# Moving the sample's new retention states ahead of block 0's output projection

### What is the reference?

```python
def retention_chunk(state, q, k, v, log_gamma):
    ...
    cross = jnp.einsum('bnhd,bhde->bnhe', q, state) * q_decay[None, :, :, None]
    k_decay = jnp.exp((L - 1.0 - n)[None, :] * log_gamma[:, None])
    new_state = (jnp.exp(L * log_gamma)[None, :, None, None] * state
                 + jnp.einsum('bmhd,hm,bmhe->bhde', k, k_decay, v))
    return inner + cross, new_state

def mix_output(ro, rg, do, lam_init, w_out):
    B, T = ro.shape[:2]
    ret = head_norm(ro).reshape(B, T, RET_WIDTH) * jax.nn.silu(rg)
    dif = head_norm(do).reshape(B, T, DIFF_WIDTH) * (1.0 - lam_init)
    return jnp.concatenate([ret, dif], axis=-1).astype(w_out.dtype) @ w_out
...
    hp = hp + mix_output(ro, rg, do, lam_init, w_out[l])                              # "mix"
    hp = hp + cross_attend(hp, g_cross[l], w_mq[l], w_mo[l], mk, mv)                  # "mq", "cross", "mo"
    hp = hp + peer_ffn(rms_norm(hp, g_ffn[l]), w_pq[l], sub_keys[l], peer_u[l], peer_v[l])   # "pq", router, experts
```

### What does the change do?

The making of the eight states, with the copy of the sample's retention row, moves from behind the second mq job of block 0 to behind the transposition ("turn") of block 0's mixed rows, ahead of block 0's two mix jobs. The head norm of blocks 1 to 3 moves on VectorE behind block 0's cross norm. The late value tiles are spread anew (none after the first mix job, two after the second, two after the first mq job, three after the second), and the turn of block 1's mixed rows moves behind the second mq job. The gathers of late tiles from the fourth on now wait for the states as well.

```diff
-LATE_FIRST = 5
+LATE_FIRST = 0
...
             xt_block(N_MIX[0], 0)
-            head_sqrt(1, 1, NBLK)
...
                     xt_block(N_EV["cross", b], b)
+                if g == 0:
+                    head_sqrt(1, 1, NBLK)
...
                 if b == 3:
                     head_norm(0, 0, 1, SQ)
-            head_norm(1, 1, NBLK, SQ)
+            state_rows_laid()
+            dve.wait_ge(s["states_loaded"], 16 * DB)
+            for b in range(DB):
+                new_state(b)
+            dve.wait_ge(s["tile_used_pe"], new_states)
+            for h in range(H):
+                last = dve.tensor_copy(RKEY[0:DB, SMP, P * h:P * h + P], PS[32 * h:32 * h + DB, 2, P * h:P * h + P])
+            last.then_inc(s["ret_rows"], 1)
...
                 if g == 0:
+                    head_norm(1, 1, NBLK, SQ)
                     value_sums(LATE)
-                    state_rows_laid()
                     dve.wait_ge(s["tile_used_pe"], ring_values)
...
-                    dve.wait_ge(s["states_loaded"], 16 * DB)
-                    for b in range(DB):
-                        new_state(b)
...
-            jobs("rv", between_rv)
-            mixed_turn(0)
-            xt_ready(N_MIX[0] + 1)
-            jobs("mix0", lambda i: late_values(2))
...
             def new_states_made():
                 pe.wait_ge(s["rqm_ready"], 1)
-                pe.wait_ge(s["mkT_done"], 4)
+                pe.wait_ge(s["xt_done"], N_MIX[0] + 1)
...
+            jobs("rv", between_rv)
+            mixed_turn(0)
+            new_states_made()
+            jobs("mix0", lambda i: late_values(2 * i))
...
                 expert_step(g, ("mq", i))
                 if g == 0 and i == 0:
-                    mixed_turn(1)
+                    late_values(2)
+                    pe.wait_ge(s["ret_rows"], 2 * NB + 1)
                     pe.wait_ge(s["mkr_loaded"], 16)
                     for e in range(4):
-                        if e == 2:
-                            late_values(1)
-                            xt_ready(N_MIX[1] + 1)
...
                 if g == 0 and i == 1:
-                    new_states_made()
-                    late_values(2)
+                    pe.wait_ge(s["mkT_done"], 4)
+                    mixed_turn(1)
+                    late_values(3)
```

More of the change, by code:

```diff
@@ L1568, in _ @@
                 if g == 0:
-                    dve.wait_ge(s["ret_rows"], 2 * NB + 1)
                     sample_half(2, 0, at("t", 2048, 512))
@@ L2053, in _ @@
                     cweigh(DB - 1)
-                if g == 0:
-                    pe.wait_ge(s["ret_rows"], 2 * NB + 1)
                 for b in blocks:
```

### Where does the old version spend its time?

How to read it: one execution, slowest core, us unless ns; L and a number is a source line. 1 busy time by engine, 2 the same in 40 slices (tenths; PEclk the granted TensorE clock), 3 DMA queues, 4 the chain that set the end, 5 groups by cost and what they waited for, 6 DMA issues and landing times.

```text
span 2165.4 us, 17784 instructions
## 1 busy us (share of the span) xinstructions
PE 1454.9 (67%) x6236; PEld 649.0 (30%) x6236; DVE 1341.7 (62%) x2863; ACT 206.0 (10%) x465; POOL 1081.7 (50%) x1126
## 2 busy tenths in 40 slices
PE   6989999888523429999343599992007993005998
PEld 3434455335511214433220134650002220001222
DVE  3888853443898865611789721777999906994101
ACT  3113400011000000011100001110000000000000
POOL 1521102210146656555544445567777777776773
PEclk9999999899766659999655799996558997557999
DMA  7888415985689989999989989999999999999997
GB/s 283 318 310 309 171 66 202 353 309 174 243 337 401 406 350 394 404 363 348 407 335 356 353 330 344 387 358 409 409 409 409 409 409 410 410 411 409 409 409 300
DMA packets 219129, 748.24 MB, mean 346 GB/s; under 512 B 20400, under 2 KB 25264, under 8 KB 208672
## 3 DMA queue, kind: packets, MB, share of 16 engines
q0 software_dynamic: 160368, 616.91, 73.0%
q1 hardware_dynamic: 50480, 121.24, 15.2%
q10 hardware_dynamic: 8192, 8.95, 1.2%
HBM read 736.98 MB, written 10.04 MB: 345 GB/s over the span
## 4 chain that ended last, share of the span: by engine, by line
PE 43%; DMA 23%; DVE 14%; POOL 10%; issue 7%; ACT 1%; SPq 0%; DVEq 0%; ACTq 0%; POOLq 0%
PE ps L1920 18%; DMA arena<-in_peer_u,arena 13%; PE ps L1704 12%; POOL arena L656 10%; DVE arena L1344 7%; DMA arena<-in_peer_v,arena 6%; PE ps L2105 4%; DVE arena L1007 4%; DMA arena<-in_cache_diff_k,arena 2%; PE ps L1808 1%; PE ps L2095 1%; DMA arena<-in_cache_diff_v,arena 1%; PE ps L2118 1%; DMA arena<-in_consts 1%; PE ps L1661 1%
## 5 line engine op out<-in xcount | busy, mean ns | idle before, releaser
L656 POOL DMA_INDIRECT arena<-in_peer_u,arena x520 | 488.1, 939 | 382.0 <-DVE arena L1344 214.5
L1344 DVE CUSTOM_DVE_ANT_0 arena<-arena,ps 128x1024 f32<-128x1024 f32 x512 | 610.6, 1218 | 60.9 <-DMA arena<-in_peer_u,arena 44.9
L656 POOL DMA_INDIRECT arena<-in_peer_v,arena x520 | 495.1, 952 | 283.0 <-PE ps L1920 151.5
L1920 PE MATMUL ps<-arena 128*32 128x512 f32 x2048 | 556.5, 603 | 11.3 <-DMA arena<-in_peer_v,arena 5.8
L1704 PE MATMUL ps<-arena 128*128 128x512 f32 x896 | 413.0, 616 | 7.8 <-ACT arena L709 7.8
L1920 PEld LDWEIGHTS ps<-arena 128*32 128x32 f32 x2048 | 151.5, 110 | 382.1 <-issue 282.2
L1704 PEld LDWEIGHTS ps<-arena 128*128 128x128 f32 x896 | 172.3, 197 | 228.8 <-issue 218.4
L1007 DVE TENSOR_TENSOR arena<-arena 128x256 f32<-128x256 f32 (+11 forms) x299 | 189.1, 667 | 32.4 <-DMA arena<-bias_lines 11.2
L1911 PE MATMUL ps<-arena 128*128 128x128 f32 x4 | 1.5, 374 | 290.7 <-DVE arena L1007 290.7
L1007 DVE TENSOR_TENSOR arena<-arena,ps 128x512 f32<-128x512 f32 (+6 forms) x59 | 48.9, 831 | 224.2 <-PE ps L1704 86.9
L650 POOL DMA_INDIRECT arena<-in_cache_diff_v,arena x32 | 31.2, 975 | 206.3 <-PE ps L1808 183.7
(11 more groups left out here) (231 smaller groups left out, 1206.5 us busy)
## 6 DMA issues: line engine op xcount, KB each, us to landing
arena<-in_w_pq SPq DMA_DIRECT2D x12, 2048.0 KB, 18.1
arena<-in_w_in SPq DMA_DIRECT2D x7, 2048.0 KB, 12.1
arena<-in_w_out SPq DMA_DIRECT2D x6, 2048.0 KB, 14.5
arena<-in_w_mq SPq DMA_DIRECT2D x6, 2048.0 KB, 17.9
arena<-in_w_mo SPq DMA_DIRECT2D x6, 2048.0 KB, 19.6
arena<-in_peer_u,arena POOLq DMA_INDIRECT x520, 10.8
arena<-in_peer_v,arena POOLq DMA_INDIRECT x520, 14.1
arena<-in_cache_mem_k SPq DMA_DIRECT2D x8, 1024.0 KB, 6.9
```

What stands on the lines that cost most here:

```text
L656: return pool.indirect_dma_start(slot, None, table[0], bass.IndirectOffsetOnAxis(idx.bitcast(U32), 0))
L1344: dve.tensor_tensor_reduce(row, row, x_copy(b), 1.0, 0.0, ALU.mult, ALU.add, DOTS[:, k:k + 1]).then_inc(s["u_used"], 1)
L1920: last = pe.matmul(PS[32 * j:32 * j + 32, 6 + half, :], window(n, i, j), row[:, 512 * half:512 * half + 512], start=(n == 0 and i == 0), s ...
```

### How long did it take before?

| what | value |
|---|---|
| time, median of 3 runs | 2168.11 us (2166.53 to 2170.78) |
| the profiled execution: time, span | 2167.25 us, 2165.4 us |
| TensorE matmul busy | 1454.9 us (67%) |
| VectorE busy | 1341.7 us (62%) |
| ScalarE busy | 206.0 us (10%) |
| GpSimd busy | 1081.7 us (50%) |
| DMA | 748.24 MB, mean 346 GB/s |
| chain that ended last | PE 43%, DMA 23%, DVE 14%, POOL 10%, issue 7% |

### Did it help?

Run time stayed within half a per cent, up by 0.26%.

The changed kernel takes 2177.66 us (median of 17 runs, 2172.57 to 2186.16), the kernel before 2171.32 us (17 runs, 2166.53 to 2178.93). The ratio is 1.0026 with a 95% interval of 1.0014 to 1.0039: slower by 0.26%, about 5.6 us.

What follows compares the result with a forecast made beforehand. Block 0's serial chain was taken to set the time: -13.6 + 9 + 1.5, about -3 us, less about 2 us given back by the stores, gives -1 us. Forecast 2167 us, range 2161 to 2173.

Steps and rivals of the forecast that it cites:

- What bounds the change: Block 0's serial chain, from mix jobs to router picks that start the expert gathers: a shift reaches the end about one for one.
- The states ahead of the mix jobs, +9 us: Block 0's mix jobs wait for state loads and states; the second mix job ends 8 to 10 us later.
- The states gone from behind the mq jobs, -13.6 us: TensorE's work on the states behind block 0's second mq job leaves the chain, saving 13.6 us.
- the shifted value tiles, +1.5: Behind block 0's mq jobs: one more tile after each, one turn less after the first; 1 to 2 us together.
- The stores, +2 us: ScalarE's eight state stores, bunched ahead of block 0's query copy, give back about 2 us.
- The sum: Over block 0's chain: -13.6 + 9 + 1.5, about -3 us; with the stores' 2 us given back, -1 us.
- The strongest way to a slower end: TensorE keeps the 9.37 us pace for second mix and mq jobs, states landing at 416.7 us: about 2174 us.

### Why was the prediction wrong?

**Main cause.** The kernel became slower by 0.26% (ratio 1.0026, interval 1.0014 to 1.0039) because ScalarE, which now found all eight state stores ready at once, spent 17.3 us issuing six of them ahead of its copy of block 0's turned queries. TensorE idled 15.21 us there, where it had idled 1.11 us. With the stores alone put where the states are made, the idle time was 1.11 us again and the kernel took 2167.83 us, 0.9972 of the kernel before (0.9956 to 0.9987). The kernel before with nothing but its stores bunched took 2182.4 us, 1.0033 of its time without that (1.0015 to 1.0051).

**What bounds the change: right.** The prediction said that block 0's serial chain carries the change to the end about one for one. From the first state load to the first expert gather the profiled execution grew by 7.4 us, from that load to its end by 5.4 us, and the time by about 5.6 us (0.26% of 2171.32).

**The states ahead of the mix jobs, +9 us: right, a little high.** The prediction had the first mix job start near 427 us and the second end 8 to 10 us later than before. With the 7.8 us taken off by which the turn of block 0's mixed rows came late in the profiled execution after, it started at 427.0 us, and the second ended 6.1 us later than before; counted from the first state load, the stretch up to the end of the mix jobs grew by 7.1 us. The two jobs, now back to back, took 14.04 us together, where they had been forecast at 16 to 18 us.

**The states gone from behind the mq jobs, -13.6 us, and the shifted value tiles, +1.5: right in kind, low in size.** Together they were forecast at -12.1 us. The stretch from the mix jobs to the query turn shrank by 13.7 us, not by 12.1. The first mq job took 7.15 us instead of 9.37: in this stretch the granted clock was at its full level, 2.4 GHz (1.00), where it had averaged 0.92.

**The stores, +2 us: wrong, and this is the step that failed.** The prediction saw that the eight stores would be bunched ahead of the query copy, but gave them about 2 us. The term measured 14.1 us of idle time (15.21 less 1.11). Another 1.6 us followed: behind that long idle time the scores took 5.32 us instead of 3.74, and the granted clock of the stretch averaged 0.82 instead of 1.00. The trace before showed eight issues of 0.38 us, 1.5 us apart, and the prediction had no row of a bunch. The number of unfinished stores alone does not explain the difference: before, five stores were issued at 0.38 us each before the first had landed (6.6 us behind its issue), while after the change the fourth took 9.63 us, beside 3.49 MB of weights and tiles.

**The sum.** The terms without the stores were forecast at about -3 us; they measured 7.1 - 13.7 = -6.6 us. With +15.7 us in the stretch of the stores and -1.7 us behind it, where the first mo job ran faster, this is +7.4 us in the profiled execution. Apart from the change, the kernel before itself came out at 2171.32 us over 17 runs, 3.2 us above the 2168.11 us of three runs that the forecast started from.

**The strongest way to a slower end: not what happened.** The prediction had TensorE stay at the pace of the 9.37 us job. It ran its mq jobs in 7.15 and 7.05 us, and the kernel was slower all the same.

**What stays open.** Whether bytes or the number of small pieces holds the issue was not tried (a store is 256 KB in rows of 512 bytes), and in which way other transfers lengthen an issue is not shown. Nor is the full gain of the kernel with early stores explained: timed, it is faster by 0.28%, about 6 us, while its profiled execution is only 2.2 us shorter than the profiled one of before from the first state load to the first gather. Part of this may be the choice of executions: the profiled one of before (2167.25 us) is among the fastest of its kernel. In the kernel with only its stores bunched, TensorE once idled 8.63 us ahead of the first mq job, and the mq weights landed 19.9 to 26.5 us after their issue (16.7 to 24.2 us in the profiled execution of before), against 7.8 to 11.7 us in the reordered kernels. So the old order may lose time to these weights in some executions; that is a guess from one execution.

### What carries over to other kernels?

A DMA issue stands in the program of the engine that issues it, and eight stores issued in a row held that engine for 9 to 19 us here, though a single issue took 0.38 us before. The long holds stood beside other transfers, and one came even where the stores were spaced out. When work is moved earlier, look at what its consumers' waits had spaced out: move the stores along with the work that makes their data, to a place where the issuing engine has nothing else to do. An engine that looks idle by its busy time (ScalarE was busy 9% of the span here) may still be held at issue, which only its queue's rows show.

### What did the runs show of the hardware that was not expected?

- Issues of equal stores on one queue took 0.39 to 0.91 us in a bunch, as long as no other queue moved bytes. The eighth, beside two gathered tiles, took 4.32 us, and beside late tiles and a weight load one took 9.63 us.
- Spacing did not settle it. About 1.5 us apart in the kernel before, all eight took 0.38 to 0.39 us, although a weight load was running at first. In the kernel with early stores, where the first four stood 1.5 to 2.6 us apart, the fourth took 4.31 us, with tiles (0.65 MB) and weights (0.97 MB) moving during that issue and only 0.13 MB of the stores.
- Idle time of TensorE had a second price: the sixteen matmuls of the scores took 3.74 us behind 1.11 us of idle time, 5.32 us behind 15.21 us and 5.59 us behind 7.29 us.
